# Attention values computed transposed, from scaled probabilities, in the first mixer

### Which function is being tuned?

```python
def mixer(x, w_in, a_w_uk, a_w_uv, c_sinks, w_branch, w_o, cos, sin):
    h = x @ w_in
    (a_q, a_c, a_iq, a_ik, a_iw, b_q, b_k, b_v, c_q, c_k, c_v, gates) = jnp.split(h, ...)
    ...
    o_a = dsa_attention(qa, ka, va, iq, ik, a_iw)      # 4 heads, top-64 keys by an index score
    o_b = moba_attention(...)                          # 4 heads, causal
    o_c = swa_sink_attention(..., c_sinks)             # 8 heads, window 128, a sink in the softmax's sum
    ga, gb, gc = jnp.split(jax.nn.sigmoid(gates), N_BRANCH, axis=-1)
    merged = ga * (o_a @ wa) + gb * (o_b @ wb) + gc * (o_c @ wc)
    return merged @ w_o
```

### What does the change do?

The softmax's sums are inverted before the values, ScalarE scales the probabilities in place, and the transposes wait for that. The value matmul holds the value head as the stationary operand and moves the transposed probabilities, so that the values come out with head channels on partitions. ScalarE copies them from their bank as the high part of the branch operand and VectorE subtracts for the low part; for two of the branches the operand lies where half of the rotated heads lay. The quads of transposes and `attn` are gone.

```diff
@@ plan_mixer1
     gate()
+    scale(0)
     for i, (grp, tt) in enumerate(groups):
...
             step("topk", tiles=rounds[i], whole={1: 0, 5: 1}.get(i))
         gate()
         step("probs_t", n_t=1 + tt, **here)
-        if i == 6:
-            step("attn_t", n_t=2, quads=[(0, 2), (1, 2)])
-        if last:
-            step("attn_t", n_t=1, quads=[(0, 0)])
         if not last:
             exp(i + 1)
         gate()
+        if not last:
+            scale(i + 1)
         step("values", n_t=1, **here)
-    step("attn_t", n_t=1, quads=[(1, 0)])
     gate()
@@ ScalarE
-                    if kind == "attn_t":
-                        act_xt(t + st["t"], 2, st["quads"])
-                    if kind == "rt":
+                    if kind == "scale":
+                        kn, i = P * (1 + st["tt"]), st["n"]
+                        act.wait_ge(inv_ready, 8 * l + (i + 1))
+                        pr = probs[:, i % 2, 0:4 * kn].rearrange("p (h k) -> p h k", h=4)
+                        for h in range(4):
+                            act.activation(pr[:, h, :], pr[:, h, :], ACT.Copy, scale=inv_sum[:, i % 2, h:h + 1])
+                        act.drain().then_inc(scaled_ready, 1)
+                    elif kind == "values":
+                        tf = t + st["t"]
+                        act.wait_ge(t_ready, tf.value(1, 1))
+                        act.activation(values1_at(0, st), t_bank[tf.slot(2)][:, 0:256].rearrange("p (a b) -> p a b", a=2),
+                                       ACT.Copy).then_inc(xt_hi_ready, 1)
+                    elif kind == "rt":
@@ TensorE
                     elif kind == "probs_t":
-                        pe.wait_ge(probs_ready, 8 * l + (i + 1))
+                        pe.wait_ge(scaled_ready, 8 * l + (i + 1))
...
-                        for j, h in enumerate((0, 2, 1, 3)):
+                        for pair in range(2):
                             for kt in range(1 + tt):
-                                v = (...)
-                                last = pe.matmul(bank[:, j * DH:(j + 1) * DH], probs_t[:, kt, j, :], v,
-                                                 start=(kt == 0), stop=(kt == tt))
+                                for half in range(2):
+                                    h = 2 * pair + half
+                                    v = (...)
+                                    last = pe.matmul(bank[half * DH:(half + 1) * DH, pair * P:(pair + 1) * P], v,
+                                                     probs_t[:, kt, 2 * half + pair, :], start=(kt == 0), stop=(kt == tt))
@@ VectorE
+                    if kind == "scale":
+                        i, b = st["n"], st["n"] % 2
+                        dve.wait_ge(probs_ready, 8 * l + (i + 1))
+                        if st["grp"] >= 2:
+                            dve.tensor_tensor(row_sum[:, b, :], row_sum[:, b, :], sink_exp[:, b, :], ALU.add)
+                            dve.drain()
+                        dve.reciprocal(inv_sum[:, b, :], row_sum[:, b, :])
+                        dve.drain().then_inc(inv_ready, 1)
...
                     elif kind == "values":
-                        dve.wait_ge(probs_ready, 8 * l + (i + 1))
-                        if grp >= 2:
-                            dve.tensor_tensor(row_sum[:, b, :], row_sum[:, b, :], sink_exp[:, b, :], ALU.add)
-                            dve.drain()
-                        dve.reciprocal(inv_sum[:, b, :], row_sum[:, b, :])
-                        dve.drain()
-                        dve.wait_ge(t_ready, tf.value(1, 1))
-                        for half in range(2):
-                            dve.tensor_tensor(attn[...], t_bank[tf.slot(2)][...], inv_sum[...].to_broadcast([P, 2, DH]), ALU.mult)
-                        dve.drain().then_inc(t_free[tf.slot(2)], 1)
-                        dve.sem_inc(attn_ready, 1)
+                        i, tf = st["n"], t + st["t"]
+                        dve.wait_ge(xt_hi_ready, At(4 + i, (l, 20)).value(1, 1))
+                        dve.tensor_tensor(values1_at(1, st), t_bank[tf.slot(2)][:, 0:256].rearrange("p (a b) -> p a b", a=2),
+                                          values1_at(0, st).bitcast(F32), ALU.subtract).then_inc(t_free[tf.slot(2)], 1)
+                        if i in (5, 7):
+                            dve.drain().then_inc(xt_ready, 1)
```

More of the change, by code:

```diff
@@ L58 @@
 G_LAYER, G_ROUND = 40, 2 * NE + 4
-T_LAYER, T_ROUND = 48, 4 + 6 * NG
+T_LAYER, T_ROUND = 44, 4 + 6 * NG
 S_LAYER, S_ROUND = 11, NG
@@ L130, in exp, with scale @@
         step("exp", grp=groups[i][0], tt=groups[i][1], n=i)
+    def scale(i):
+        step("scale", grp=groups[i][0], tt=groups[i][1], n=i)
     assert TOPK == 64
@@ L165, in plan_mixer1 @@
         gate()
+        if not last:
+            scale(i + 1)
         step("values", n_t=1, **here)
-    step("attn_t", n_t=1, quads=[(1, 0)])
     gate()
     assert next(quarters, None) is None
-    assert t == 4 + 2 + 8 + 12 + 8 + 4 and s == S_LAYER - 1
+    assert t == 4 + 2 + 8 + 12 + 8 and s == S_LAYER - 1
     return steps, t
@@ L412, in build @@
         gate = sb("gate", [P, TT, N_GATE], scope=mix1)
-        rot = sb("rot", [P, TT, 2048], scope=mix1)
+        whole_rot = mix1.enter_context(ExitStack())
+        rot = sb("rot", [P, TT, 2048], scope=whole_rot)
+        whole_rot.close()
+        attn_hi = sb("attn_hi", [P, 4, TT * P], F32R, scope=mix1)
+        sb("rot_rest0", [P, DM], scope=mix1)
+        attn_lo = sb("attn_lo", [P, 4, TT * P], F32R, scope=mix1)
+        sb("rot_rest1", [P, DM], scope=mix1)
+        attn_ab = (attn_hi, attn_lo)
         rot_t = sb("rot_t", [P, N_RB, TT * P], scope=mix1)
@@ L429, in build @@
         inv_sum = sb("inv_sum", [P, 2, 4], scope=mix1)
-        attn = rot[:, :, 0:DM]
         merged = rot[:, :, DM:2 * DM]
@@ L532, in build @@
         kv_lat_done, returned = sem("kv_lat_done"), sem("returned")
-        relu_ready, chosen_ready, max_ready, probs_ready, probs_t_ready, attn_ready = (
-            sem(n) for n in ("relu_ready", "chosen_ready", "max_ready", "probs_ready", "probs_t_ready", "attn_ready"))
+        relu_ready, chosen_ready, max_ready, probs_ready, probs_t_ready, inv_ready, scaled_ready = (
+            sem(n) for n in ("relu_ready", "chosen_ready", "max_ready", "probs_ready", "probs_t_ready", "inv_ready", "scaled_ready"))
         gate_ready, merged_ready, var_ready, rstd_ready, out_ready, row_out = (
@@ L657, in build, with values1_at @@
         TILE = [[(tt, kq) for kq in range(2)] for tt in range(TT)]
+        def values1_at(part, st):
+            a, q = 2 * st["grp"], st["tt"] * P
+            if st["grp"] < 2:
+                return attn_ab[part][:, a:a + 2, q:q + P]
+            return (xt_hi, xt_lo)[part][:, 4 + a:6 + a, q:q + P]
         def values_xt(xt, st):
@@ L1540, in _ @@
                     rot_blocks(st)
[L1542 to L1552, removed]
                 for st in PLAN1:
                     kind = st["kind"]
[L1555 to L1559, removed]
                     if kind == "rt":
@@ L1563, in _ @@
                         n = st["n"]
-                        pe_block(u + (10 + 2 * n), f + (12 + 2 * n), halves=(st["half"],), parts=(st["h"],),
-                                 between=(lambda: attn_quads(last_quad)) if (n, st["half"], st["h"]) == (5, 1, 1) else None)
+                        pe_block(u + (10 + 2 * n), f + (12 + 2 * n), halves=(st["half"],), parts=(st["h"],))
                     elif kind == "index":
@@ L1602, in _ @@
                         pe.wait_ge(probs_t_ready, 8 * l + (i + 1))
-                        for j, h in enumerate((0, 2, 1, 3)):
+                        for pair in range(2):
                             for kt in range(1 + tt):
-                                v = (kv_lat[:, kt, DH:2 * DH] if grp == 0 else
-                                     qkv[:, kt, B_V + h * DH:B_V + (h + 1) * DH] if grp == 1 else
-                                     qkv[:, kt, C_V + (grp - 2) * DH:C_V + (grp - 1) * DH])
-                                last = pe.matmul(bank[:, j * DH:(j + 1) * DH], probs_t[:, kt, j, :], v,
-                                                 start=(kt == 0), stop=(kt == tt))
+                                for half in range(2):
+                                    h = 2 * pair + half
+                                    v = (kv_lat[:, kt, DH:2 * DH] if grp == 0 else
+                                         qkv[:, kt, B_V + h * DH:B_V + (h + 1) * DH] if grp == 1 else
+                                         qkv[:, kt, C_V + (grp - 2) * DH:C_V + (grp - 1) * DH])
+                                    last = pe.matmul(bank[half * DH:(half + 1) * DH, pair * P:(pair + 1) * P], v,
+                                                     probs_t[:, kt, 2 * half + pair, :], start=(kt == 0), stop=(kt == tt))
                         last.then_inc(t_ready, 1)
@@ L1649, in _ @@
                                 for k in (2 * h, 2 * h + 1):
```

(50 more changed lines are left out.)

### Where does the old version spend its time?

One profiled execution on the slowest core, in us unless ns is written; L12 is line 12 of the kernel. 1 busy time (PEld: TensorE's weight loads), 2 busy tenths in 40 slices (PEclk: granted clock), 3 DMA queues, 4 the chain that ended last, 5 costly groups with the idle time before them and its releaser, 6 DMA issues.

```text
span 2395.8 us, 39476 instructions
## 1 busy us (share of the span) xinstructions
PE 2300.9 (96%) x11114; PEld 1875.5 (78%) x11114; DVE 1753.8 (73%) x2348; ACT 1402.0 (59%) x1880; POOL 235.2 (10%) x296
## 2 busy tenths in 40 slices
PE   9998999999998999999999988999999999999998
PEld 7777788878777788877887767788878877777887
DVE  6778888887778888887556888765565568787555
ACT  5653777774653777774445566454454456765444
POOL 0000000000000000000000791000000009800000
PEclk9999999999999999999999999999999999999999
DMA  7444899994444899995555444466555554454652
GB/s 265 130 138 136 308 338 331 346 330 157 132 150 141 300 339 329 346 341 167 186 185 176 149 142 166 158 207 187 184 185 187 183 171 142 152 171 156 211 184 96
DMA packets 277776, 497.32 MB, mean 208 GB/s; under 512 B 20512, under 2 KB 112848, under 8 KB 277632
## 3 DMA queue, kind: packets, MB, share of 16 engines
q1 hardware_dynamic: 273440, 481.60, 60.1%
q0 software_dynamic: 4192, 14.02, 1.9%
HBM read 494.50 MB, written 1.05 MB: 207 GB/s over the span
## 4 chain that ended last, share of the span: by engine, by line
PE 68%; DVE 14%; DVEq 7%; issue 5%; ACT 3%; DMA 2%; ACTq 1%; PEldq 1%; PEld 0%; SPq 0%; POOLq 0%
PE g_bank L599 13%; PE g_bank L601 13%; PE g_bank L600 13%; PE s_bank L601 8%; PE s_bank L599 8%; PE s_bank L600 8%; DVE w_lo L588 5%; DVE conv_y L2577 2%; DVEq L2571 1%; PE t_bank L1712 1%; DMA w_raw<-in_moe_w_down_dram 1%; DVEq L2214 1%; ACT w_hi L583 1%; PE t_bank L1861 1%; DVE row_max L2238 1%
## 5 line engine op out<-in xcount | busy, mean ns | idle before, releaser
L588 DVE TENSOR_TENSOR w_lo<-w_raw,w_hi 128x1024 fp32r<-128x1024 f32 x929 | 1116.9, 1231 | 362.9 <-ACT w_hi L583 337.0
L583 ACT ACTIVATE w_hi<-w_raw 128x1024 fp32r<-128x1024 f32 x929 | 966.2, 1058 | 436.7 <-PE s_bank L601 187.4
L599 PE MATMUL g_bank<-w_hi,xt_hi 128*128 128x512 f32 (+1 forms) x1152 | 461.4, 400 | 20.0 <-DVEq L651 10.8
L601 PE MATMUL g_bank<-w_hi,xt_lo 128*128 128x512 f32 (+1 forms) x1152 | 450.4, 391 | 0.0
L600 PE MATMUL g_bank<-w_lo,xt_hi 128*128 128x512 f32 (+1 forms) x1152 | 450.2, 391 | 0.0
L599 PEld LDWEIGHTS g_bank<-w_hi,xt_hi 128*128 128x128 f32 x1152 | 219.1, 190 | 77.5 <-issue 22.7
L601 PEld LDWEIGHTS g_bank<-w_hi,xt_lo 128*128 128x128 f32 x1152 | 218.9, 190 | 46.1
L599 PE MATMUL s_bank<-w_hi,xt_hi 128*128 128x512 f32 x640 | 252.6, 395 | 0.0
L600 PEld LDWEIGHTS g_bank<-w_lo,xt_hi 128*128 128x128 f32 x1152 | 219.4, 190 | 41.1
L601 PE MATMUL s_bank<-w_hi,xt_lo 128*128 128x512 f32 x640 | 249.7, 390 | 0.0
L600 PE MATMUL s_bank<-w_lo,xt_hi 128*128 128x512 f32 x640 | 249.4, 390 | 0.0
(11 more groups left out here) (339 smaller groups left out, 2702.1 us busy)
## 6 DMA issues: line engine op xcount, KB each, us to landing
w_raw<-in_w_in_dram SPq DMA_DIRECT2D x192, 512.0 KB, 4.6
w_raw<-in_moe_w_gate_dram SPq DMA_DIRECT2D x128, 512.0 KB, 5.3
w_raw<-in_moe_w_up_dram SPq DMA_DIRECT2D x128, 512.0 KB, 5.5
w_raw<-in_moe_w_down_dram SPq DMA_DIRECT2D x128, 512.0 KB, 5.4
w_raw<-in_ffn_w_gate_dram SPq DMA_DIRECT2D x176, 256.0 KB, 2.9
w_raw<-in_ffn_w_up_dram SPq DMA_DIRECT2D x176, 256.0 KB, 3.1
w_raw<-in_ffn_w_down_dram SPq DMA_DIRECT2D x88, 512.0 KB, 3.5
w_raw<-in_w_branch_dram SPq DMA_DIRECT2D x40, 512.0 KB, 4.6
```

The source lines that it names most:

```text
L583: nc.scalar.activation(half_of(w_hi, u, h), half_of(w_raw, u, h), ACT.Copy).then_inc(hi_ready, 1)
L588: nc.vector.tensor_tensor(half_of(w_lo, u, h), half_of(w_raw, u, h), half_of(w_hi, u, h).bitcast(F32), ALU.subtract).then_inc(lo_ready, 1)
L599: nc.tensor.matmul(dst, a_hi, b_hi, start=first, stop=False)
L601: return nc.tensor.matmul(dst, a_lo, b_hi, start=False, stop=last)
```

### What were the times without the change?

| what | value |
|---|---|
| median time of 3 runs | 2397.66 us (2397.62 to 2398.36) |
| time of the profiled execution | 2397.44 us |
| span of the profile | 2395.8 us |
| TensorE matmuls, busy | 2300.9 us (96%) |
| VectorE, busy | 1753.8 us (73%) |
| ScalarE, busy | 1402.0 us (59%) |
| GpSimd, busy | 235.2 us (10%) |
| chain that ended last | PE 68%, DVE 14%, DVEq 7%, issue 5%, ACT 3% |

### What was expected?

The prediction took TensorE and VectorE as both full in the first-block mixers' attention. Per layer +9 us of waits less 4.5 us of removed work gave +4.5, +9 us for two: 2406 us, range 2390 to 2417.

### What happened to the run time?

Slower: a run takes 0.56% more time than it did.

The kernel after takes 2412.52 us (median), against 2398.36 us before: the ratio is 1.0056, 95% interval 1.0044 to 1.0069, so 14 us slower. The before here is the median of five executions, 0.7 us above that of the three on record ahead.

A forecast was written before the change was run, and what follows sets the result against it.

The forecast's parts named there:

- VectorE is full and the scaling makes it wait: First-block attention: VectorE waits for ScalarE's scaling and copy; sum to scores about 3.1 us in place of 1.38.
- Some 9 us a layer lost in the groups with top-k rounds: First-block mixers' attention: 1.3 to 1.9 us lost in each of six groups, some 9 us a layer.
- Some 4.5 us a layer won at the end of the stretch: TensorE, end of attention: sixteen transposes and idle time removed, about 4 us; value matmuls maybe 0.5 us more.
- The sum, +9 us for two layers: Both first-block mixers: +9 - 4.5 = +4.5 us a layer, +9 us for two.
- the time would be 2386 us if the scaling hid: Attention: scaling hides under gate projection, VectorE's lag shrinks; some 6 us a layer saved, 2386 us; chance of faster 0.27.
- The saving on the value matmuls: End of the attention stretch: half-width stationary operands may save another 0.5 us.
- The fall of the granted clock: Attention stretch, TensorE: falls behind waits are most of the loss; filling the waits gives 2398 to 2404 us; no chance given.
- The rival that ScalarE was overloaded: Attention stretch: ScalarE's added work fills it; 2405 to 2415 us even with the reciprocal moved; no chance given.

### Why was the prediction right in direction and short in size?

The main cause: the change put ScalarE's scaling of the probabilities between VectorE's reciprocal and TensorE's transposes, in the stretch where VectorE set the pace, and VectorE's reciprocal stands behind its top-k rounds. So VectorE waits for ScalarE, which waits for VectorE. The kernel went from 2398.36 to 2412.52 us. With the reciprocal alone moved ahead of the top-k rounds it took 2395.15 us. With the scaling done by a constant, so that it waited for no reciprocal (this leaves the softmax's normalization out), it took 2386.69 us, 26 us less. The constant also made ScalarE's copies shorter, by 6 us in two layers; so the wait is worth 20 us or more, and it turned a gain into a loss of 14 us.

Point by point:

- That VectorE is full and the scaling makes it wait: right. Per group the reading was that VectorE's time for the values would go from 1.38 to about 3.1 us; the trace has 3.34 us, and one round from scores to scores went from 9.17 to 11.13 us. The estimates for ScalarE, from its rows at 1024 and 512 columns, were 1.6 us for four heads and 0.4 us for the copy; measured 1.70 and 0.38 us.
- Some 9 us a layer lost in the groups with top-k rounds: right, and 1 us short. From the second group's scores to the last group's it was 10.0 us more (53.66 to 63.66 us), the same in both layers.
- Some 4.5 us a layer won at the end of the stretch (from the last group's scores to the transposes of the merged branches), by the removed transposes and cheaper value matmuls: this term was too large. Measured were 2.4 us in the first layer and 4.1 in the second. The removed transposes and their waits are real, but the last group's transposes now wait too, 1.56 and 1.41 us, for the scaling; the prediction had no such wait there. In the first layer TensorE's granted clock fell behind this wait (0.79 on average over 8 us), in the second it stayed at 1.00, and that is 1.7 of the 1.8 us between them: from these transposes on, the first layer took 27.77 us and the second 26.11. With the scaling left out altogether the same part was 6.4 us shorter than before (36.20 against 42.56 us), so the removed work was, if anything, under-estimated.
- The sum, +9 us for two layers, came out as +13.5 us in the two parts and +14 us in the time. The forecast of 2406 us was 6.5 us low; about 2 us of that are the loss and 2.5 us the gain, and both errors went the same way.
- That the time would be 2386 us if the scaling hid: the run with the constant took 2386.69 us, but that it agrees so closely is in part luck. The prediction counted some 6 us a layer of removed work. With no scaling at all the kernel took 2382.06 us, 16 us less than before, so 8 us a layer; the scaling by a constant, which did not hide, took 4.6 us of the 16 back.

The saving on the value matmuls was put at 0.5 us at the end of the stretch. From the value matmuls to the next scores a two-tile group went from 1.82 us (140.89 to 142.71) to 1.02 us (151.41 to 152.43), a one-tile group from 0.93 to 0.59 us, so 1.1 us in the last two groups. The Trainium skill's page "TensorEngine Tiling (Array Packing)", section "When to Use Tiling", names this swap of the stationary and the moving operand: with a moving side of 64 columns or fewer, swap them and tile the columns by two. The same page's table, section "Theoretical Speedup", gives up to 2 times; the trace shows 1.8 (1.82 / 1.02). In the part with the top-k rounds no such saving reached the time: VectorE's round set the pace there.

The fall of the granted clock was the strongest rival, and in the part with the top-k rounds it is a symptom. In the whole change TensorE's clock read 0.50 (1.2 GHz) from 126.0 to 129.0 us, behind 3.51 us in which it stood idle, and four such places in the first layer look like 6.8 us of lost work (windows of 6 to 9 us at 0.72, 0.81, 0.72 and 0.79: what each lacks to 1, times its length). With TensorE kept busy by products that nobody reads, the clock read 1.00 over the whole part, and the kernel took 2409.55 us, only 3 us less: the loop of VectorE and ScalarE still took 11.12 us a group. The exception is the fall behind the last group of the first layer, where no such loop runs: without it that stretch was 1.6 us shorter.

The rival that ScalarE was overloaded falls as well: with its scaling unchanged and only the reciprocal moved, the kernel was 17 us faster than with the whole change. By a constant, and waiting for nothing, the scaling cost 4.6 us (2386.69 against 2382.06 us with no scaling). The 8.5 us between the moved reciprocal and the constant are the shorter copies (6 us at most) and the path from exponentials through reciprocal to scaling, which the moved reciprocal shortens but doesn't hide: the first group's transposes still waited 2.52 us. How the two share them isn't shown, and neither is how the gain of the other changes could be kept with a true normalization.

### What carries over to other kernels?

When a step moves from behind a product to ahead of it, read where its input stands in the producing engine's order: a 0.2 us reciprocal behind 2 us of unrelated work made TensorE wait for both. Two engines that each hold in-order lists and hand a value back and forth within one group form a loop, and its length, not any engine's busy time, can set the pace, as the 11.13 us a group did here; look for it in the chain of waits before counting what was removed. A low granted clock next to waits is tested by filling the waits: if the time stays, something else paces the stretch. And a run that is to take out a wait alone must be read for its durations too: here the constant factor also made each copy about 0.1 us shorter.

### What was not expected of the hardware?

Nearly the same wait did not always lower the clock: TensorE waited 2.51 us before the first group's transposes in the whole change and the granted clock over 93 to 99 us was 0.72, while in the run with the reciprocal moved it waited 2.52 us at the same place and the clock there read 1.00. Within the whole change a wait of 1.56 us in the first layer was followed by three us at 0.50 (167 to 170 us), and one of 1.41 us at the same place of the second layer by none. A weight load of 64 columns took 136 ns where one of 128 columns took 191 ns, and, with the two halves side by side, a group of sixteen float32 matmul records moving 128 columns each took 1.02 us, less than the 1.82 us of sixteen that moved 64 columns with the full width loaded.
